# RWKV-7 block inverses: substitution in place on the packed blocks, in one piece ahead of the state sums

## The diff under test

VectorE no longer makes a transposed copy of the packed blocks before it substitutes: the substitution runs in place on the packed tile, with rows and columns changed over in both of its operations, so the tile that comes out is the transposed of what it was, and the two DMA sources change places. All rows of job n+1 are done in one piece ahead of the state sums of job n; rows 16 to 30 no longer stand behind them.

```diff
@@ -1064,7 +1064,7 @@
         W6, W5 = view(RB + 20480, 2, 8, 64), view(RB + 15360, 2, 8, 32)
         St = view(RB + 16384, 2, RC, 64)
         Yx = view(RB + 17408, 2, 8, 64)
-        pk, Yk, YTk = (view(RB + 18432 + 1024 * n, 32, 32)[0:64] for n in range(3))
+        pk, YTk = (view(RB + 18432 + 2048 * n, 32, 32)[0:64] for n in range(2))
         ptmp = view(RB + 21504, 256)[0:64]
         headT = view(RB + 18432, RC, P)[64:80]
         inv = view(RB + 19456, 2 * T)[64:80]
@@ -1129,13 +1129,13 @@
                 sp.wait_ge(ev['pk_out'], 128 * (n + 1))
                 sp.dma_start(pk.rearrange("p r s -> p (r s)"), scr).then_inc(ev['pk_in'], 16)
                 sp.wait_ge(ev['subst'], n + 1)
-                sp.dma_start(scr_y, Yk.rearrange("p r s -> p (r s)")).then_inc(ev['y_out'], 16)
+                sp.dma_start(scr_y, pk.rearrange("p r s -> p (r s)")).then_inc(ev['y_out'], 16)
                 sp.wait_ge(ev['yt_in'], n + 1)
                 sp.dma_start(scr_t, YTk.rearrange("p r s -> p (r s)")).then_inc(ev['y_out'], 16)
                 sp.wait_ge(ev['y_out'], 32 * (n + 1))
                 for x in range(2):
                     d = direction(n, x)
-                    kept, other = (scr_t, scr_y) if d == 0 else (scr_y, scr_t)
+                    kept, other = (scr_y, scr_t) if d == 0 else (scr_t, scr_y)
                     for b in range(4):
                         o = 32 * b
                         sp.dma_start(px[o:o + 32, x, :, o:o + 32], blocks(kept, x, b)).then_inc(ev['unpacked'], 16)
@@ -1504,7 +1504,7 @@
 
             def turn_inverse(n):
                 a.wait_ge(ev['subst'], n + 1)
-                S.copy(YTk.rearrange("p r s -> p s r"), Yk).then_inc(ev['yt_in'], 1)
+                S.copy(YTk.rearrange("p r s -> p s r"), pk).then_inc(ev['yt_in'], 1)
 
             def merges(n):
                 px = PX[:, n % 2]
@@ -1692,16 +1692,15 @@
             def substitute(n, rows):
                 if 0 in rows:
                     v.wait_ge(ev['pk_in'], 16 * (n + 1))
-                    step(V.tensor_copy(Yk, pk.rearrange("p r s -> p s r")))
-                    step(V.memset(Yk.rearrange("p r s -> p (r s)")[:, 0:1024:33], 1.0))
+                    step(V.memset(pk.rearrange("p r s -> p (r s)")[:, 0:1024:33], 1.0))
                 for j in rows:
                     if j == 0:
                         continue
                     m = 31 - j
-                    t = ptmp[:, 0:m * j].rearrange("p (i c) -> p i c", i=m)
-                    step(V.tensor_tensor(t, pk[:, j, j + 1:32].unsqueeze(2).to_broadcast([64, m, j]),
-                                         Yk[:, j, 0:j].unsqueeze(1).to_broadcast([64, m, j]), ALU.mult))
-                    ins = V.tensor_tensor(Yk[:, j + 1:32, 0:j], Yk[:, j + 1:32, 0:j], t, ALU.add)
+                    t = ptmp[:, 0:m * j].rearrange("p (c i) -> p c i", i=m)
+                    step(V.tensor_tensor(t, pk[:, 0:j, j].unsqueeze(2).to_broadcast([64, j, m]),
+                                         pk[:, j, j + 1:32].unsqueeze(1).to_broadcast([64, j, m]), ALU.mult))
+                    ins = V.tensor_tensor(pk[:, 0:j, j + 1:32], pk[:, 0:j, j + 1:32], t, ALU.add)
                     if j < 30:
                         step(ins)
                     else:
@@ -1744,12 +1743,11 @@
             own_factors(0)
             own_products(0)
             key_factors(0)
-            substitute(0, range(0, 16))
+            substitute(0, range(0, 31))
             for n in range(JOBS):
                 more = n + 1 < JOBS
                 if n == 3:
                     own_keys(1, 2)
-                substitute(n, range(16, 31))
                 key_products(n)
                 if more:
                     own_factors(n + 1)
@@ -1759,7 +1757,7 @@
                     key_factors(n + 1)
                 first_values(n)
                 if more:
-                    substitute(n + 1, range(0, 16))
+                    substitute(n + 1, range(0, 31))
                 if n // 2 < 3:
                     states(n)
                 if n >= 4:
```

## The program it belongs to

```python
def wkv7_scan(r, w, k, v, kk, a, s0, reverse, emit):
    def step(S, inp):
        r_t, w_t, k_t, v_t, kk_t, a_t = inp
        sa = jnp.einsum('bhvk,bhk->bhv', S, -kk_t)
        S = (S * w_t[:, :, None, :] + sa[..., None] * (kk_t * a_t)[:, :, None, :]
             + v_t[..., None] * k_t[:, :, None, :])
        y = jnp.einsum('bhvk,bhk->bhv', S, r_t) if emit else None
        return S, y
    xs = tuple(jnp.moveaxis(t, 1, 0) for t in (r, w, k, v, kk, a))
    s_fin, ys = lax.scan(step, s0, xs, reverse=reverse)
    return (jnp.moveaxis(ys, 0, 1) if emit else None), s_fin
```

## Where the time went without the edit

| What | us |
|---|---|
| kernel, median of 3 runs | 4052.26 (4051.78 to 4053.88) |
| the profiled execution's own time | 4049.98 |
| its span in the profile | 4048.1 |
| TensorE busy | 3782.6 (93%) |
| VectorE busy | 1308.6 (32%) |
| ScalarE busy | 527.5 (13%) |
| first line of a substitution step (L1702), 240 instructions | 77.5 |
| second line of a substitution step (L1704), 240 instructions | 77.6 |

### One profiled run, no edit

One profiled execution on the slowest core, in us unless ns is written; L12 is line 12 of the kernel. 1 busy time (PEld: TensorE's weight loads), 2 busy tenths in 40 slices (PEclk: granted clock), 3 DMA queues, 4 the chain that ended last, 5 costly groups with the idle time before them and its releaser, 6 DMA issues.

```text
span 4048.1 us, 43228 instructions
## 1 busy us (share of the span) xinstructions
PE 3782.6 (93%) x18522; PEld 2979.1 (74%) x18522; DVE 1308.6 (32%) x1913; ACT 527.5 (13%) x881; POOL 163.4 (4%) x166
## 2 busy tenths in 40 slices
PE   8999999986889789999899999999899979999979
PEld 2544456545878678888788888888788857888857
DVE  1286361225677420000422122100143251171160
ACT  1100001223444200001000000000101120101120
POOL 0020000000000100000000000000040000050000
PEclk9999998987677789999999999999999988999989
DMA  7877423101111234444344444444234413344303
GB/s 311 348 307 306 176 83 102 63 0 42 31 31 26 78 145 145 156 146 167 124 152 149 154 146 155 146 155 154 106 135 146 146 42 115 121 149 146 135 32 125
DMA packets 124322, 546.29 MB, mean 135 GB/s; under 512 B 56464, under 2 KB 58640, under 8 KB 60960
## 3 DMA queue, kind: packets, MB, share of 16 engines
q1 hardware_dynamic: 110272, 452.50, 31.7%
q10 hardware_dynamic: 13904, 91.64, 5.8%
HBM read 530.46 MB, written 13.63 MB: 134 GB/s over the span
## 4 chain that ended last, share of the span: by engine, by line
PE 61%; DVE 2%; ACT 1%; issue 1%; ACTq 0%; DVEq 0%; POOLq 0%
PE ps L394 57%; PE ps L2488 1%; PE ps L2249 0%; PE ps L2496 0%; PE ps L2244 0%; PE ps L424 0%; DVE arena L2545 0%; ACT arena L2623 0%; PE ps L2230 0%; DVE arena L2701 0%; PE ps L2497 0%; DVE arena L2010 0%; DVE arena L2684 0%; DVE arena L2465 0%; DVE arena L2019 0%
## 5 line engine op out<-in xcount | busy, mean ns | idle before, releaser
L394 PE MATMUL ps<-arena,ring 128*128 128x256 f32 (+2 forms) x11872 | 2767.1, 396 | 66.5 <-issue 19.0
L394 PEld LDWEIGHTS ps<-arena,ring 128*128 128x128 f32 x11872 | 2266.4, 191 | 563.2 <-issue 247.5
L645 DVE SCALAR_TENSOR_TENSOR arena<-arena,small 128x512 f32<-128x512 f32 x240 | 198.2, 826 | 22.4 <-DVE arena L645 9.4
L1993 DVE TENSOR_TENSOR arena<-ps,arena 128x1024 f32<-128x1024 f32 x12 | 14.3, 1222 | 396.7 <-ACT arena L1979 396.7
L537 PE MATMUL ps<-ring,small 128*2 128x512 f32 x256 | 104.2, 599 | 16.8 <-DVE small L505 16.8
L2368 DVE SCALAR_TENSOR_TENSOR arena<-arena,col 128x255 f32<-128x255 f32 (+29 forms) x180 | 108.2, 601 | 6.4
L537 PEld LDWEIGHTS ps<-ring,small 128*2 128x2 f32 x256 | 20.3, 85 | 98.4 <-issue 80.5
L2112 DVE TENSOR_TENSOR arena<-ps,arena 128x1024 f32<-128x1024 f32 x11 | 13.5, 1225 | 239.2 <-PE ps L394 239.0
L2376 POOL TENSOR_TENSOR arena<-arena 128x1024 f32<-128x1024 f32 x2 | 4.7, 2346 | 2094.9 <-ACT arena L2317 2094.9
L2091 ACT ACT_TABLE_LOAD x11 | 14.1, 1283 | 535.1 <-DVE arena L2125 535.1
L1704 DVE TENSOR_TENSOR arena<-arena 64x30 f32<-64x30 f32 (+14 forms) x240 | 77.6, 323 | 8.3
(11 more groups left out here) (395 smaller groups left out, 2999.7 us busy)
## 6 DMA issues: line engine op xcount, KB each, us to landing
ring<-in_weights SPq DMA_DIRECT2D x420, 1024.0 KB, 4.8
arena<-in_ada_late ACTq DMA_DIRECT2D x64, 1024.0 KB, 7.7
arena<-in_x ACTq DMA_DIRECT2D x2, 2048.0 KB, 17.2
arena<-in_ctx ACTq DMA_DIRECT2D x1, 2048.0 KB, 21.3
keep_h<-arena ACTq DMA_DIRECT2D x1, 2048.0 KB, 8.6
keep_o<-arena ACTq DMA_DIRECT2D x1, 2048.0 KB, 7.0
pack<-ring SPq DMA_DIRECT2D x64, 32.0 KB, 1.6
arena<-pack SPq DMA_DIRECT2D x8, 256.0 KB, 3.3
```

What stands on the lines that cost most here:

```text
L394: mm = M.matmul(o, ring[:, slot, k, c0:c0 + w], rhs, start=(kc == 0), stop=(kc == ktiles * WK - 1))
L645: ins = V.scalar_tensor_tensor(part[:, b], late[:, s, k], c, part[:, b], ALU.mult, ALU.add)
L1993: V.tensor_tensor(dst[:, 4 * b:4 * b + 4], ps[:, 4 * h:4 * h + 4, 0:T], spread(c[:, 4 * b:4 * b + 4], 4, T), ALU.mult).then_inc(dve_step.s ...
```

## Timing with the edit

Slower: a run takes 0.53% more time than it did.

| | before | after |
|---|---|---|
| kernel, median (lowest to highest), 5 runs each | 4052.26 us (4051.49 to 4055.53) | 4072.43 us (4070.03 to 4079.95) |
| ratio after to before, 95% interval | | 1.0053 (1.0042 to 1.0064) |
| span of the profiled execution | 4048.1 us | 4070.3 us |
| TensorE busy | 3782.6 us | 3784.0 us |
| VectorE busy | 1308.6 us | 1299.2 us |

A forecast was written before the change was run, and what follows sets the result against it. The prediction took TensorE's low-rank products, held up by late state sums on VectorE, as the bound. Six handovers at about 4 us, 24 us, less 1 us for the first job's copy, gave 23 to 25 us more: 4076 us, range 4062 to 4092.

The forecast's parts named there:

- The delay of the sums: VectorE, first handover: state sums end about 23.3 us after the data land, against 15.1, so 8.2 us late.
- 0.8 of slack: Before the change, TensorE starts the low-rank products 0.8 us after the state sums end; this absorbs a little of the delay.
- The cost of a handover: Net loss per job handing on its state: 5.5 to 7 us in the first, about 4 us each over six.
- a gain, 0.6 to 1.6 us: First handover: masks and ScalarE's transposing copy no longer wait for the elimination, giving back 0.6 to 1.6 us.
- the 1 us that was counted: First job: the removed VectorE copy of the packed blocks saves 1 us, subtracted from the handovers' 24 us.
- a rival at 4038 us: Unpacking and merges start 2 us sooner in seven jobs, stall hidden elsewhere: 4038 us; faster by over 0.2% given 0.10.

## Looking back

### Why the prediction was right, and where its terms were off

The forecast was a slower kernel, 4076 us with a range of 4062 to 4092; measured were 4072.43 us against 4052.26 us before, a ratio of 1.0053 (1.0042 to 1.0064). In what follows a stretch goes from the start of one job's elimination (the substitution in its packed blocks) to the start of the next; the eight jobs make eight, and the six between the first and the last are called handovers.

- **The main cause is the order on VectorE, and it was named.** TensorE may not begin the low-rank products of the job after next until VectorE has added the state sums of the current job (in two jobs the output sums behind them, too). The change puts rows 16 to 30 of the next job's elimination, 10.7 us of work, in front of those sums. With the row order alone put back and the in-place form kept, the kernel took 4053.41 us, 0.9995 of the kernel before (0.9984 to 1.0005). With the order alone, on the old form with its copy, it took 4088.69 us against 4056.90 us before on the same chip. So the in-place form does not cost, and the order carries the loss.
- **The delay of the sums was sized right.** Forecast was that they end 23.3 us after the start of the elimination, in the first handover; the trace after shows 23.1 (1002.29 to 1025.41), against 15.1 before. The low-rank products begin 7.25 us later, counted from the same start (23.18 us for 15.93), where 8.2 less 0.8 of slack was forecast. TensorE, which never waited there before, waits 3.4 to 6.0 us in five of the six handovers, 21.6 us in all. The remaining one, the third, grew by 6.5 us without such a wait: VectorE, done with the sums, stood still 1.50 us for TensorE, which was busy for 27.48 us up to its low-rank products in the place of 21.63, at a granted clock of 0.50 for 0.57. So the wait for the sums doesn't account for every handover.
- **The cost of a handover was too small by a term that the sum did not have.** The prediction took 5.5 to 7 us for the first handover and about 4 us each on average. The lengths from start to start grew by 8.6, 5.2, 6.5, 6.6, 6.8 and 0.9 us, 5.8 on average; 28.7 of these 34.5 us lie ahead of the low-rank products, 5.8 behind their start. Behind their start the forecast counted on a gain, 0.6 to 1.6 us in the first handover. A gain was there, as TensorE's key-value products stood still for 0.56 us in the place of 2.04 (in the trace of before the profile names no cause for the 2.04 us; that it was mostly the masks was inferred). Even so the part behind their start grew by 1.4 us in the first handover. After each of the five stalls the low-rank products ran slower, and that is the term that was left out: 3.76 and 3.54 us behind a wait of 4.56 us, where they took 1.88 and 1.95 us before. Over the six handovers that is about 11.7 us more in these two groups (the sums of both groups less those of before: 3.5, 1.8, 0.0, 1.8, 2.8 and 1.8).
- **Why they ran slower shows in the granted clock.** In the trace after it reads 1.00 while TensorE is idle (1020.9 to 1025.4), 0.51 while the two groups run, and 1.00 again from 1032.4 on; before it is 1.00 for these groups. So they ran at the 1.2 GHz level after the idle time instead of at 2.4 GHz. Over the two groups behind the other four waits it reads 0.68, 0.68, 0.56 and 0.68, where it was 1.00 before. The Trainium skill describes this in "TensorE: Matmul & The Clock Gate", section "HAM oscillation — how this bites in real kernels": a wait between groups of products makes the group behind it start at the lower clock (there it is a wait for a DMA). This trace agrees, with 3.76 us for 1.88 behind the first of the waits. Windows of the trace after (columns as before: stretch, length, PE, PEld, DVE, ACT and POOL busy, granted clock, DMA share, GB/s):

```profile
1020.90:1025.40 4.50, 0.01 (x1) 0.00 (x0) 4.09 (x15) 2.08 (x3) 0.00 (x0) 1.00 0.11 25
1025.40:1032.40 7.00, 6.93 (x21) 4.87 (x22) 0.01 (x1) 1.02 (x1) 0.00 (x0) 0.51 0.10 21
1032.40:1036.00 3.60, 3.60 (x20) 2.90 (x18) 0.00 (x0) 2.31 (x2) 0.00 (x0) 1.00 0.02 5
```

- **The first and the last stretch gave back more than the 1 us that was counted.** The first became 2.1 us shorter and the last 5.0 us (70.21 to 65.17 us). In the last one TensorE's wait for the masks behind the elimination fell from 8.36 to 0.90 us, while a wait of 3.60 us for the output sums came up that was not there before, and the transposing copy came no more than 0.4 us earlier after the start (25.6 to 25.2 us: 1351.37 less 1325.74, 1381.31 less 1356.11). The rest, 4.6 us, lies behind that copy, where the matrix products ran nearer to full speed: the inverse times values took 5.32 us in the place of 7.09, and the granted clock behind the copy is 0.90 against 0.70. With the last job alone in one piece and all others split as before, the kernel took 4050.11 us against 4053.41 us with every job split, with overlapping intervals, and that copy started 4.5 us earlier. With the order alone, on the old form with its copy, the last stretch was 69.49 us, 0.7 us shorter than before. So most of the 5.0 us goes with a higher clock in this one execution; how much of it the earlier elimination brings is not settled.
- **The sum came out near by luck, from terms that offset each other.** Forecast were 23 to 25 us. In the traces the six handovers lost 34.5 us, the first and the last stretch gave back 7.2, and the rest of the program was 5 us shorter; the measured medians differ by 20.2 us. The handovers were sized too low, for one by the slow products that the sum left out, and the give-back at both ends too low as well.
- **The way to a faster kernel did not open.** The prediction named a rival at 4038 us, which needed unpacking and merges that start 2 us earlier. The elimination does end early, but ScalarE makes the transposed copy only behind the gates and decays of the next job, and starts it at 1038.09 us, 14 us after the elimination ended.
- **It is a threshold, not a charge for work put ahead.** With rows 0 to 22 ahead of the sums, 5.9 of the 10.7 us, the kernel took 4047.47 us, 0.998 of before (0.997 to 0.9989): the longest wait at the low-rank products is then 1.23 us.

Left open: about 5 us by which the two profiled executions differ outside the stage in the direction of a smaller loss, how the 5.0 us of the last stretch divide between the earlier elimination and the clock, what made the third handover longer, and what the copy costs in the new order: 11.6 us by the medians, about 9 us for eight copies with their gaps, and the intervals don't tell these apart.

### What to carry to other kernels

When work is moved forward on an engine that runs in program order, look for what it now stands in front of, and for who waits for that: here rows that fit into VectorE's own wait cost nothing, and what goes beyond the moment at which TensorE arrives is a stall of TensorE. Move as much as fits before the consumer comes (rows up to 22 here), not all of it. An operation that falls into a wait can be removed without effect, as the copy under the old order (0.9995). The same operation can weigh its full length once the order puts it on the path: with all rows ahead, the kernel with the copy took 4088.69 us, 31.8 us above the kernel before, and the one without it 20.2 us above its own.

### What the runs showed of the hardware

A stall of TensorE could cost more than its own length: behind a wait of 4.56 us two groups of products took 7.30 us instead of 3.83. The output-row products of the last job took 3.79 us behind a wait of 8.39 us (in place, order of before) and 2.06 us behind one of 0.89 (the last job alone in one piece). Not every wait did so: with the copy kept and all rows ahead, one of 3.34 us was followed by 1.98 and 1.95 us. On VectorE the transposed way through the packed tile is as fast here as the old one: its first operand takes one value from each row, 128 bytes apart, and the median multiplication took 342 ns after and 341 ns before, over 240 of the same shapes each.
